# Two sample state products in two halves of the array at once, decay moved into mask and group norm, another planner setting

## The chip, the cores and the metric

The kernel runs as one program on all eight cores of one Trainium2 chip. Each core has TensorE (PE in the profile, with its weight loads as PEld), VectorE (DVE), ScalarE (ACT), GpSimd (POOL) and the queues that issue transfers (SP among them). No core talks to another: each takes one sequence of the prompt and sixteen of the 128 decoding sequences. The time is that of the slowest core, in microseconds of the device.

## The reference

One inference step of a two-layer trunk. Layer 0 mixes by retention, layer 1 by sliding-window attention, and each is followed by a SwiGLU block. What the change touches is retention, one chunk at a time:

```python
scores = jnp.einsum('bihd,bjhd->bhij', q, k) * decay   # decay[i, j] = gamma_h ** (i - j) for i >= j
o = jnp.einsum('bhij,bjhe->bihe', scores, v)
q_dec = q * jnp.exp((idx + 1.0)[:, None] * lg[None, :])[None, :, :, None]
o = o + jnp.einsum('bihd,bhde->bihe', q_dec, S)
k_dec = k * jnp.exp((C - 1.0 - idx)[:, None] * lg[None, :])[None, :, :, None]
S_new = jnp.exp(C * lg)[None, :, None, None] * S + jnp.einsum('bjhd,bjhe->bhde', k_dec, v)
...
o = rms_norm(o).reshape(B, T, hv)          # per-head group norm (no affine)
y = (jax.nn.silu(g.astype(F32)) * o).astype(h.dtype) @ w_out
```

There are 4 heads, with 256 key and 512 value channels. The prompt has 2048 tokens in chunks of 128 and starts from a state of zero; each decoding sequence ("sample") has 4 tokens and brings a state of 256 x 512 per head, which is read, used, updated and written back. The group norm divides each row of `o` by its root mean square, so a factor on a whole row drops out of it but for the epsilon of 1e-6.

## The kernel before

Each core works on a prompt of 2048 tokens (16 tiles of 128) and on 16 samples with 4 tokens each, held together as 64 more rows. Four stages follow one another: retention, SwiGLU, attention, SwiGLU. Everything is bf16 on TensorE with sums in the eight PSUM banks of 512 float32 per partition.

**Retention** (`retention`, from line 905) loops over four heads; in a head over four strips of 512 tokens; in a strip over four chunks of 128. A strip begins with the projections of q and k (32 matmuls of 512 columns), their rotation by `rope` on VectorE through the two buffers `ta` and `tb`, and the gate projections. The first strip of a head also runs `sample_pre`, which does the same for the 64 sample rows, and opens the bank `osi`, pinned until the head ends, in which the output of the samples is summed. Each chunk then does two things side by side. For the prompt: transposes of k, the projection of v, the update of the state `Sf`, scores under the mask `decT`, the output from scores and from the decayed query `qd` times the old state `Sb`, group norm (`gn_elem`, with the reciprocal root in `rsq` on GpSimd), transposes of the gated rows (`gn_tr`) and the output projection (`gn_out`), which lags a chunk. And for one sample per chunk: its state comes in by a transfer of 512 KB, is copied to bf16 (`S0b`), is multiplied by the decayed query of that sample (`qpad`, 64 columns, zero but for the sample's own 4) into `osi`, and is updated by the product of `kpad` (the keys of that sample, the other rows masked to zero by `rowmask`) and `v_s`. Both products are pairs of 512-column matmuls, one for each half (hf) of the 256 key channels:

```python
for hf in range(2):
    self.mm(self.psf(osi)[0:NS, :], qpad[r][:, hf, :], S0b[:, hf, :], False, (b == NB - 1 and hf == 1),
            [qpk, "S0b"], osk)
...
for hf in range(2):
    self.mm(self.psf((ui[0], ui[1] + hf)), kpad[r][0:NS, hf * 128:(hf + 1) * 128], v_s[0:NS, :], True, True, [kpk, "v_s"], [uk[hf]])
```

**The order** isn't written out. Every operation of the whole program is recorded through helpers (`mm` at line 698, `tr` at 702, `act` at 708, `tt` at 715, `ts` at 719, `stt` at 725), so most instructions carry a helper's line in the profile. `schedule` then walks through modelled time: for each engine it looks at the first operations by program order, takes the one that could start earliest (the lowest in program order among equals), books its modelled duration and gives out PSUM banks. Three rules bind the banks. A tile may be opened only if it is at most `AHEAD` (12) places beyond the oldest one that has no bank yet. The last `RESERVE` (2) banks go only to that oldest one. And nothing that was recorded behind a pinned tile gets a bank before the pinned one has its own. The engines run the resulting lists in order, with semaphores between them.

## Time and profile before

| | |
|---|---|
| median of 3 runs | 2051.95 us (2050.99 to 2052.11) |
| the profiled execution | 2049.9 us |
| its span on the slowest core (core 5) | 2048.3 us |
| spans of the eight cores | 2038.8 to 2048.3 us |
| mean granted TensorE clock of the cores | 0.983 to 0.988 |
| busy: PE, DVE, ACT, POOL | 94%, 53%, 35%, 12% of the span |

The profile shows one execution on the slowest core. A matmul's duration in it is a latency, and successive ones overlap; what a stream of them takes is read from the distance of their starts. A form such as `64*128 64x512` is weights of 64 rows and 128 columns against 64 rows and 512 columns of data. TensorE's granted clock is given as a share of 2.4 GHz; its other level is 1.2 GHz.

### The profile page before, as it was taken

What the parts mean: (1) busy time and instruction counts of PE and PEld (TensorE: products, weight loads), DVE (VectorE), ACT (ScalarE), POOL (GpSimd) and SP (SyncE); (2) the same over time, 40 slices, a digit from 0 to 9 for tenths busy, and PEclk for the clock granted to TensorE, in tenths of its full rate; (3) what the DMA queues carried; (4) which work ended last, traced back from release to release, by engine and by line L of the source; (5) the groups of instructions that cost most, each with busy time, mean ns of one, the idle gap of its engine ahead of it and who ended that gap; (6) DMA issues with size and microseconds to landing.
All of it is one profiled execution on the core that took longest, in us unless ns stands there. A gap on an engine that the chain in (4) does not pass through costs nothing.

```text
span 2048.3 us, 29990 instructions; the slowest of 8 cores (2038.8 to 2048.3 us)
## 1 busy us (share of the span) xinstructions
PE 1933.2 (94%) x10858; PEld 883.7 (43%) x10858; DVE 1095.2 (53%) x1599; ACT 721.0 (35%) x1177; POOL 251.8 (12%) x463
## 2 busy tenths in 40 slices
PE   4989999999989999999999998898989999999998
PEld 2434444444434444444444444444444444444444
DVE  3677767766667864334334466655653333333444
ACT  2655444444436661111111155655654111111111
POOL 2211100101101120000000014223221000000000
PEclk9999999999999999999999999999999999999999
DMA  9935633833653271544023224000064040330213
GB/s 185 202 120 133 149 123 104 170 101 104 142 140 103 94 147 20 79 63 62 8 39 49 29 32 62 1 1 4 1 85 55 10 63 9 54 49 14 32 42 129
DMA packets 104255, 154.18 MB, mean 75 GB/s; under 512 B 6384, under 2 KB 57072, under 8 KB 104048
## 3 DMA queue, kind: packets, MB, share of 16 engines
q0 software_dynamic: 59920, 59.91, 21.6%
q1 hardware_dynamic: 44192, 92.36, 14.1%
q8 instruction: 90, 1.47, 0.3%
q14 instruction: 53, 0.43, 0.1%
HBM read 167.47 MB, written 48.76 MB: 106 GB/s over the span
## 4 chain that ended last, share of the span: by engine, by line
PE 86%; ACT 4%; DVE 3%; issue 3%; DMA 2%; POOL 1%; DVEq 0%; ACTq 0%; POOLq 0%; SPq 0%
PE PS L698 83%; ACT R L708 4%; PE PS L702 3%; DVE R L715 2%; DVE R L725 1%; DMA R<-w_ret_in 1%; DMA R<-w_ffn_in 1%; POOL R L715 1%; DMA R<-xp 0%; DMA R<-ck 0%; POOL R L719 0%; ACT L708 0%; POOL R L199 0%; DVEq L520 0%; DVE R L732 0%
## 5 line engine op out<-in xcount | busy, mean ns | idle before, releaser
L698 PE MATMUL PS<-R 128*128 128x512 bf16 (+6 forms) x9576 | 1870.8, 352 | 66.6 <-ACT R L708 28.2
L698 PEld LDWEIGHTS PS<-R 128*128 128x128 bf16 (+2 forms) x9576 | 804.4, 99 | 1047.0 <-issue 255.0
L715 DVE TENSOR_TENSOR R<-R,PS 128x1024 f32<-128x1024 f32 (+3 forms) x509 | 479.6, 949 | 661.5 <-PE PS L698 636.1
L708 ACT ACTIVATE R<-PS 128x512 bf16<-128x512 f32 (+7 forms) x666 | 406.5, 624 | 1147.4 <-PE PS L698 1020.9
L708 ACT ACTIVATE R<-R 128x1024 bf16<-128x1024 f32 (+4 forms) x298 | 287.2, 974 | 142.6 <-DVE R L715 41.5
L715 DVE TENSOR_TENSOR R<-PS,R 128x128 bf16<-128x128 f32 (+8 forms) x270 | 178.1, 681 | 124.7 <-PE PS L702 54.9
L725 DVE SCALAR_TENSOR_TENSOR R<-PS,R 128x512 f32<-128x512 f32 (+2 forms) x228 | 140.1, 638 | 60.5 <-PE PS L698 30.0
L715 POOL TENSOR_TENSOR R<-R 128x1 f32<-128x1 f32 (+5 forms) x238 | 153.1, 651 | 113.0 <-DVE R L715 91.1
L725 DVE SCALAR_TENSOR_TENSOR R<-R,PS 128x1024 f32<-128x1024 f32 x128 | 152.5, 1216 | 19.2 <-PE PS L698 15.7
L702 PE MATMUL PS<-R 128*128 128x128 bf16 (+1 forms) x1282 | 119.6, 225 | 42.5 <-ACT R L708 27.5
L702 PEld LDWEIGHTS PS<-R 128*128 128x128 bf16 (+1 forms) x1282 | 87.2, 100 | 111.1 <-issue 90.4
L715 DVE TENSOR_TENSOR R<-R 128x512 bf16<-128x512 f32 (+6 forms) x206 | 106.2, 543 | 26.1 <-PE PS L698 11.8
L719 POOL TENSOR_SCALAR R<-R 128x1 f32<-128x1 f32 (+1 forms) x136 | 30.5, 224 | 667.3 <-ACT R L708 666.0
L199 POOL DMA_DIRECT2D R<-w_ffn_in x24 | 21.7, 906 | 629.3 <-PE PS L698 603.3
L735 DVE MEMSET R<- 128x8 bf16 (+6 forms) x81 | 12.1, 151 | 47.8 <-PE PS L698 45.4
L708 ACT ACTIVATE R<-PS,R 128x256 bf16<-128x256 bf16 (+1 forms) x68 | 31.8, 469 | 13.9 <-PE PS L702 13.8
L738 DVE TENSOR_REDUCE R<-R 128x20 f32<-128x1280 bf16 (+1 forms) x17 | 25.1, 1475 | 0.0
L199 POOL DMA_DIRECT2D R<-w_ffn_out x12 | 9.2, 764 | 101.0 <-DMA R<-w_ffn_in 59.1
L199 POOL DMA_DIRECT2D R<-w_ret_in x16 | 14.8, 926 | 49.0 <-PE PS L698 32.6
L719 DVE TENSOR_SCALAR R<-R 64x256 bf16<-64x256 bf16 x64 | 17.3, 275 | 4.0 <-ACT R L708 3.0
L708 ACT ACT_TABLE_LOAD x9 | 11.5, 1283 | 16.1 <-DMA R<-xp 8.5
L708 ACT ACTIVATION_READ_ACCUMULATOR R<-PS 128x1 f32 (+1 forms) x68 | 13.3, 195 | 0.0
(18 smaller groups left out, 53.3 us busy)
## 6 DMA issues: line engine op xcount, KB each, us to landing
R<-state SPq DMA_DIRECT2D x64, 512.0 KB, 3.9
ss_out<-R SPq DMA_DIRECT2D x64, 512.0 KB, 2.9
R<-w_ffn_in POOLq DMA_DIRECT2D x16, 1024.0 KB, 13.3
R<-xp SPq DMA_DIRECT2D x16, 512.0 KB, 12.2
R<-w_ret_in POOLq DMA_DIRECT2D x8, 1024.0 KB, 9.8
R<-w_ffn_out POOLq DMA_DIRECT2D x8, 1024.0 KB, 12.1
yp<-R SPq DMA_DIRECT2D x16, 512.0 KB, 3.3
R<-w_ffn_in POOLq DMA_DIRECT2D x8, 768.0 KB, 10.8
```

What stands on the lines that cost most here:

```text
L199: return e.dma_start(out=out, in_=in_, **kw)
L698: return self.P.op("pe", lambda e: e.matmul(real(out), lhsT=lhsT, rhs=rhs, start=start, stop=stop), reads, writes, dur=max(0.029, self._fs ...
L702: return self.P.op("pe", lambda e: e.transpose(out=real(out), in_=in_, identity=ident), reads, writes, dur=0.06)
L708: return self.P.op("act", lambda e: e.activation(out=real(out), in_=real(in_), func=func, **kw), reads, writes, dur=(0.38 if "accum_out" i ...
L715: return self.P.op(eng, lambda e: e.tensor_tensor(out=out, in0=real(in0), in1=real(in1), op=op), reads, writes, dur=self._vd(out, eng))
L719: return self.P.op(eng, lambda e: e.tensor_scalar(out=out, in0=real(in0), scalar1=s1, scalar2=None, op0=op0), reads, writes, dur=self._vd( ...
L725: return self.P.op(eng, lambda e: e.scalar_tensor_tensor(out=out, in0=real(in0), scalar=scalar, in1=real(in1), op0=op0, op1=op1), reads, w ...
L735: return self.P.op(eng, lambda e: e.memset(ap, val), (), writes, dur=0.1 + self._fsz(ap) / 2000.0)
L738: return self.P.op("dve", lambda e: e.tensor_reduce(out=out, in_=in_, axis=AX.X, op=op), reads, writes, dur=0.12 + self._fsz(in_) / 900.0)
```

## The change

*Sample products.* The product with `qpad` now writes its first half (hf 0) to partitions 0 to 63 of `osi` and its second to 64 to 127, so that the two matmuls use different columns of the array and each half is summed by itself. At the end of the head the upper part is copied into `ta` and the lower added to it, and the group norm of the samples reads `ta`. The update with `kpad` takes, for each half, only the 32 rows in which the sample's keys stand; for the second half keys and values lie swapped by 32 rows (`vs2`, `ktok_s`), so that the two matmuls use different rows of the array. `rowmask` gets a column for each half, and the masking becomes a tensor-tensor operation. `sample_pre` has the copies for the swapped layout.

*Decay.* `qd` and its table `qrow` are gone: the plain query is multiplied by the state, the masks `decT` and `sdec` hold the decay of the key alone, and the row factor that is missing is made up in the group norm, by an epsilon for each row (`epsc`).

*Planner.* `RESERVE` is 1 in place of 2, tiles recorded in retention may open 24 places ahead in place of 12, 0.095 us is booked when two successive PE instructions differ in form, the pairs are booked at half their time each (`par=2`), and a transpose at 0.057 in place of 0.06 us. `RESERVE`, the booking of forms and that of transposes act on the whole program.

```diff
-RESERVE = 2
+RESERVE = 1
+FORM_SW = 0.095
 AHEAD = 12
+AHEAD_RET = 24
...
-                        if vb.vid > held or place.get(vb.vid, 0) > oldest[0] + AHEAD:
+                        if vb.vid > held or place.get(vb.vid, 0) > oldest[0] + vb.ahead:
...
+            if e == "pe":
+                if o.form and last_form[0] and o.form != last_form[0]:
+                    st += FORM_SW
+                last_form[0] = o.form
...
-        decT[:, h, :] = np.where(diff >= 0, np.exp(np.maximum(diff, 0.0) * lg[h]), 0.0)
+        decT[:, h, :] = np.where(diff >= 0, np.exp(-(i[:, None] + 1.0) * lg[h]), 0.0)
...
+        epsc[:, h] = EPS * np.exp(-2.0 * (i + 1.0) * lg[h])
+        epsc[:NS, RH + h] = EPS * np.exp(-2.0 * (tt + 1.0) * lg[h])
...
+    def mm(self, out, lhsT, rhs, start, stop, reads, writes, par=1):
+        o = self.P.op("pe", lambda e: e.matmul(real(out), lhsT=lhsT, rhs=rhs, start=start, stop=stop), reads, writes,
+                      dur=max(0.029, self._fsz(out) * 0.000422) / par)
+        o.form = (lhsT.shape[0] + 31) // 32 * 1000 + (self._fsz(lhsT) + 31) // 32
+        return o
...
-    def rsq(self, out, in_, n, keys):
-        self.ts(in_, in_, EPS, None, ALU.add, None, keys, keys, eng="pool")
+    def rsq(self, out, in_, n, keys, eps=EPS, ekeys=()):
+        self.ts(in_, in_, eps, None, ALU.add, None, keys + list(ekeys), keys, eng="pool")
...
-            P.dma("sp", qrow, c["c_qrow"][:, h, :], slot="c3", writes=["qrow"])
...
+                P.dma("sp", epsc, c["c_epsc"][:, :], slot="c3", writes=["epsc"])
...
-                self.tt(qd_s, qr_s, qrow[:, 128:128 + NS].unsqueeze(1).broadcast_to([128, 2, NS]), ALU.mult, ["qr_s", "qrow"], ["qd_s"])
                 bi, bk = proj_tm(f"rv{h}", NS, SEQ, st_keys)
-                self.act(v_s[0:NS, :], self.psf(bi)[0:NS, :], AF.Copy, bk, ["v_s"])
+                self.act(vs2[0:NS, 0, :], self.psf(bi)[0:NS, :], AF.Copy, bk, ["vs2"])
+                for j in range(2):
+                    self.act(vs2[32 * j:32 * j + 32, 1, :], self.psf(bi)[32 - 32 * j:64 - 32 * j, :], AF.Copy, bk, ["vs2"])
...
-                self.act(ktok_s[0:NS, :], pb[0:NS, 0:2, :].rearrange("p a b -> p (a b)"), AF.Copy, tk + ["kcol"], ["ktok_s"],
-                         scale=kcol[0:NS, RH + h:RH + h + 1])
+                self.act(ktok_s[0:NS, 0:128], pb[0:NS, 0, :], AF.Copy, tk + ["kcol"], ["ktok_s"], scale=kcol[0:NS, RH + h:RH + h + 1])
+                for j in range(2):
+                    self.act(ktok_s[32 * j:32 * j + 32, 128:256], pb[32 - 32 * j:64 - 32 * j, 1, :], AF.Copy, tk + ["kcol"], ["ktok_s"],
+                             scale=kcol[32 - 32 * j:64 - 32 * j, RH + h:RH + h + 1])
...
-                    self.cp(qpad[r][:, :, 4 * b:4 * b + 4], qd_s[:, :, 4 * b:4 * b + 4], ["qd_s"], [qpk])
-                    self.ts(kpad[r][0:NS, :], ktok_s[0:NS, :], rowmask[0:NS, b:b + 1], None, ALU.mult, None, ["ktok_s", "rowmask"], [kpk])
+                    self.cp(qpad[r][:, :, 4 * b:4 * b + 4], qr_s[:, :, 4 * b:4 * b + 4], ["qr_s"], [qpk])
+                    self.tt(kpad[r][0:NS, :].rearrange("p (a b) -> p a b", a=2), ktok_s[0:NS, :].rearrange("p (a b) -> p a b", a=2),
+                            rowmask[0:NS, b, :].unsqueeze(2).broadcast_to([NS, 2, 128]), ALU.mult, ["ktok_s", "rowmask"], [kpk])
...
                     for hf in range(2):
-                        self.mm(self.psf(osi)[0:NS, :], qpad[r][:, hf, :], S0b[:, hf, :], False, (b == NB - 1 and hf == 1),
-                                [qpk, "S0b"], osk)
+                        self.mm(self.psf(osi)[64 * hf:64 * hf + 64, :], qpad[r][:, hf, :], S0b[:, hf, :], hf == 1 and b == 0, (b == NB - 1),
+                                [qpk, "S0b"], osk, par=2)
...
                     for hf in range(2):
-                        self.mm(self.psf((ui[0], ui[1] + hf)), kpad[r][0:NS, hf * 128:(hf + 1) * 128], v_s[0:NS, :], True, True, [kpk, "v_s"], [uk[hf]])
+                        rg = 32 * ((b // 8 + hf) % 2)
+                        self.mm(self.psf((ui[0], ui[1] + hf)), kpad[r][rg:rg + 32, hf * 128:(hf + 1) * 128], vs2[rg:rg + 32, hf, :], True, True,
+                                [kpk, "vs2"], [uk[hf]], par=2)
...
-                    self.tt(qdb, qb[:, :, c0:c0 + 128], qrow[:, 0:128].unsqueeze(1).broadcast_to([128, 2, 128]), ALU.mult,
-                            [qbk, "qrow"], [qdk])
...
-                        self.mm(self.psf(oi), qdb[:, hf, :], Sb[:, hf, :], False, hf == 1, [qdk, "Sb"], ok_)
+                        self.mm(self.psf(oi), qb[:, hf, c0:c0 + 128], Sb[:, hf, :], False, hf == 1, [qbk, "Sb"], ok_)
...
-            gn_elem(NS, osi, osk, sg_s, "sg_s")
+            self.act(ta[0:NS, :], self.psf(osi)[64:128, :], AF.Copy, osk, ["ta"])
+            self.tt(ta[0:NS, :], ta[0:NS, :], self.psf(osi)[0:NS, :], ALU.add, ["ta"] + osk, ["ta"])
+            gn_elem(NS, None, ["ta"], sg_s, "sg_s", RH + h, src=ta[0:NS, :])
...
+            self.ahead = AHEAD_RET
             self.retention(nn(1))
+            self.ahead = AHEAD
```

## Rows read from the trace of the kernel before

**Rows 1.** The page: busy time by engine, and slices of TensorE.

```profile
PE 1933.2 (94%) x10858; PEld 883.7 (43%) x10858; DVE 1095.2 (53%) x1599; ACT 721.0 (35%) x1177; POOL 251.8 (12%) x463
...
PE   4989999999989999999999998898989999999998
```

**Rows 2.** Busy time by stage: stretch, length, busy (count) by engine, clock, DMA.

```profile
60.00:755.00 695.00, 656.29 (x3462) 285.88 (x3462) 493.41 (x829) 354.19 (x594) 93.15 (x206) 0.99 0.50 129
755.00:1200.00 445.00, 444.51 (x2359) 205.44 (x2357) 178.57 (x204) 70.93 (x127) 20.77 (x35) 1.00 0.33 49
1200.00:1575.00 375.00, 334.52 (x2414) 162.66 (x2412) 216.54 (x313) 215.47 (x316) 109.19 (x174) 0.94 0.18 25
```

**Rows 3.** Chain of waits, 60 to 755 us: shares by engine and line.

```profile
by line: PE PS L698 78.4%; PE PS L702 4.7%; issue 4.6%; DVE R L725 4.1%; DVE R L715 3.5%; ACT R L708 3.3%; POOL R L715 0.6%; POOL R L719 0.3%; DVEq L520 0.2%; DVE R L735 0.1%; POOL R L199 0.1%; ACTq L520 0.1%; POOLq L520 0.0%; DVE R L719 0.
```

**Rows 4.** Waits of PE, 60 to 755 us: total us, times, longest.

```profile
PE PS L698 <- ACT R L708: 11.0, 18, 0.9
PE PS L698 <- DVE R L725: 9.0, 15, 1.5
```

**Rows 5.** Chain of waits, 224 to 250 us: start, us, what.

```profile
224.89 17.14 PE PS L698 x105
...
243.43 3.46 PE PS L698 x16
```

**Rows 6.** PE by form, 60 to 755 us: count, busy us, mean ns.

```profile
L698 PE MATMUL PS<-R 128*128 128x512 bf16 x2297 | 531.2, 381 | 21.9 <-ACT R L708 9.6 <-DVE R L725 8.3 <-DVE R L715 3.3
...
L698 PE MATMUL PS<-R 128*64 128x512 bf16 x198 | 55.9, 389 | 1.2 <-ACT R L708 0.8
L698 PE MATMUL PS<-R 64*128 64x512 bf16 x127 | 39.3, 383 | 3.3 <-DVE R L715 1.9 <-DVE R L725 0.7 <-DVE R L735 0.3
```

**Rows 7.** Weight loads in order of time, 302 to 310 us (retention).

```profile
305.28 0.11 PEld L698 LDWEIGHTS PS<-R 64*128 64x128 bf16 x2 [0.42 <-issue]
305.81 0.55 PEld L698 LDWEIGHTS PS<-R 128*128 128x128 bf16 x4 [0.42 <-issue]
306.78 0.14 PEld L698 LDWEIGHTS PS<-R 128*64 128x64 bf16 x2 [0.42 <-issue]
307.33 0.33 PEld L698 LDWEIGHTS PS<-R 128*128 128x128 bf16 x3 [0.41 <-issue]
```

**Rows 8.** Weight loads in order of time, 1311 to 1316 us (attention).

```profile
1314.54 0.10 PEld L698 LDWEIGHTS PS<-R 64*128 64x128 bf16 x2
1314.86 0.11 PEld L698 LDWEIGHTS PS<-R 128*128 128x128 bf16 x2 [0.23 <-issue]
```

**Rows 9.** PE by form, 1548.5 to 1548.9 us (attention of the samples).

```profile
L698 PE MATMUL PS<-R 128*64 128x16 bf16 x16 | 0.4, 179 | 0.0
...
L698 PE MATMUL PS<-R 128*64 128x128 bf16 x2 | 0.2, 223 | 0.0
```

**Rows 10.** DVE by form, 60 to 755 us: count, busy us, mean ns.

```profile
L715 DVE TENSOR_TENSOR R<-R 128x512 bf16<-128x512 f32 x60 | 41.4, 690 | 4.8 <-DVE R L725 0.5
...
L715 DVE TENSOR_TENSOR R<-R 128x256 bf16<-128x256 bf16 x62 | 25.9, 418 | 12.2 <-PE PS L698 11.8
...
L719 DVE TENSOR_SCALAR R<-R 64x256 bf16<-64x256 bf16 x62 | 16.8, 275 | 2.4 <-ACT R L708 1.3 <-PE PS L698 0.9
```

**Rows 11.** ACT by form, 560 to 600 us.

```profile
L708 ACT ACTIVATE R<-PS 64x512 bf16<-64x512 f32 x3 | 1.8, 591 | 3.3 <-PE PS L698 3.3
```

**Rows 12.** Chain of waits, 560 to 600 us: start, us, what.

```profile
572.95 0.06 DVE R L725
...
576.45 0.73 DVE R L725
...
588.88 0.30 PE PS L702 x2
```

**Rows 13.** Waits of PE, 1200 to 1575 us.

```profile
PE PS L698 <- ACT R L708: 16.5, 30, 1.3
```

**Rows 14.** DVE by form, 1200 to 1575 us.

```profile
L715 DVE TENSOR_TENSOR R<-R,PS 128x1024 f32<-128x1024 f32 x28 | 33.9, 1221 | 59.8 <-PE PS L698 47.2 <-PE PS L702 12.3
```

More of the change, by code:

```diff
@@ L62, in __init__ @@
         self.st = 0.0
+        self.form = 0
         self.know = None
@@ L589, in build_consts @@
     for h in range(RH):
-        sdec[:, h, :] = np.where(same & (dd >= 0), np.exp(np.maximum(dd, 0.0) * lg[h]), 0.0)
+        sdec[:, h, :] = np.where(same & (dd >= 0), np.exp(-(tj[:, None] + 1.0) * lg[h]), 0.0)
     c["c_sdec"] = sdec
-    cm = (np.arange(NB)[:, None] == bj[None, :]).astype(np.float32)
-    c["c_colmask"] = np.broadcast_to(cm[None], (128, NB, NS)).astype(np.float32).copy()
-    c["c_rowmask"] = (bj[:, None] == np.arange(NB)[None, :]).astype(np.float32)
+    c["c_rowmask"] = np.stack([np.roll(bj[:, None] == np.arange(NB)[None, :], 32 * k_, axis=0) for k_ in range(2)], -1).astype(np.float32)
     c["c_ident"] = np.eye(128, dtype=np.float32)
@@ L746, in bank @@
         vb = VBank(vid, n, pin)
+        vb.ahead = self.ahead
         self.P.vb_of[vid] = vb
@@ L914, in retention @@
         kr = [A(f"kr{i}", [2, 512], BF16) for i in range(2)]
-        qd = [A(f"qd{i}", [2, 128], BF16) for i in range(2)]
         ta = A("ta", [512], F32); tb = A("tb", [512], F32)
@@ L1522, in build @@
         self.init_psum()
+        self.ahead = AHEAD
         self.X = self.alloc("Xbuf", [NT + 1, D], F32)
```

49 lines of the change are left out of this document (24 added, 25 removed).

## The prediction

> **What bounds the kernel now.** I read the page from the top: busy time of the engines, then the slices. TensorE is busy for 94% of the span, VectorE for about half [rows 1]; but that average hides four stages, so the second view is busy time by stage [rows 2]. The reader is to see that the two SwiGLU stages (755 to 1200 us is the first) leave TensorE 0.5 us idle in 445, while retention (60 to 755 us) leaves 39 us of 695 and attention (1200 to 1575 us) 40 us of 375. The change edits retention and the planner of the order, so the third view is the chain of waits in 60 to 755 us [rows 3]: its two PE lines hold 83% of the time, the lines of VectorE, ScalarE and GpSimd about 12%, "issue" 5%. Retention is bound by the number of matmuls that TensorE has to stream, with short waits between. The fourth view says for whom it waits there: ScalarE and VectorE, some 0.6 us at a time (11.0 us in 18 waits) [rows 4].
>
> How much of the 695 us is streaming? Sixteen back-to-back 512-column matmuls take 3.46 us, 0.216 us each [rows 5]. In the stage 2297 + 198 + 127 matmuls of 512 columns were issued [rows 6]: 2622 x 0.216 = 566 us. The durations of about 0.38 us in those rows are latencies that overlap; the spacing is what counts.
>
> **The change, part by part.**
>
> *The sample's state products.* Each of 64 steps (16 samples, 4 heads) has two pairs of 512-column matmuls: qpad against the state (64 weight columns) and kpad against v (64 rows). Each uses half of the array. Weight loads show what a pair costs, because they can't run ahead over a change of array form: the kpad pair loads at 305.28 and the next form at 305.81, 0.53 us; the qpad pair at 306.78 and the next at 307.33, 0.55 us [rows 7]. Two streams are 2 x 0.216 = 0.43, so about 0.10 us is the change of form. Attention already has what the change builds: its score products put two 64-row halves in different rows of the array. There a pair loads at 1314.54 and the next form at 1314.86, 0.32 us [rows 8] = one stream of 0.216 plus the same 0.10. So the two row halves run at once, and the change of form stays as dear. A kpad pair should save 0.53 - 0.32 = 0.21 us. The change uses 32 rows in place of 64, which no row shows; between nothing saved and 0.21 I take 0.21, since the neighbouring row differs only in that. For column halves the nearest rows are in the attention of the samples: two 128-column matmuls of 0.223 us each cover 0.2 us together, where one after the other would be 0.054 (a quarter of 0.216) + 0.223 = 0.28, and sixteen of 16 columns cover 0.4 us [rows 9]. No row has column halves with 512 columns; bounds are 0 (one after the other) and 0.22 us. I take 0.21, as the rows at hand overlap. Sum: 64 x (0.21 + 0.21) = 26.9 us off TensorE's stream, with bounds of 0 and 27.5. Pairs were adjacent before and become ready together, so I count no added changes of form.
>
> The trace's row halves overlap to within 0.01 us of full. The Trainium skill, page "TensorE: Matmul & The Clock Gate", section "Part 3: Packing small matmuls — row/col tiling", gives less: three column tiles 2.38 times as fast and four row tiles 3.07 times, that is 0.77 to 0.79 of full overlap. By that figure a pair would cost some 0.27 in place of 0.22 us and the sum fall by about 7 us; it stays inside my range, and the measured row decides.
>
> How much of 26.9 us arrives? Where the chain runs through other engines, a faster TensorE only waits longer. With 83% of the chain on PE [rows 3] I take 0.83 x 26.9 = 22 us.
>
> *Query decay.* 64 multiplications of a 128x256 tile leave VectorE (0.418 us each, 26.8 us in all), and one small one per head. The kpad mask goes from a tensor-scalar of 0.275 us to a tensor-tensor; its nearest row is the 256-element one of 0.418, so 64 x 0.143 = 9 us more [rows 10]. VectorE nets some 15 us less of its 493 [rows 2]. In the interior that is hidden under TensorE; it is worth nothing there. The decayed mask costs nothing (same operation, other constants), and the group norm's epsilon becomes a column operand of the same GpSimd instruction: between 0 and 0.1 us on 68 of them, beside other work; I take 0. One load of a table per head goes away from SP's queue, one small one comes once; what is behind them there only moves up: 0.
>
> *Added work per head.* Two more copies of v in ScalarE (0.591 us is the 64x512 row; partitions don't change the length), three ktok copies for one, and at the end a copy of 64x512 from PSUM and an addition on VectorE (0.690 us by the 128x512 row) [rows 10, 11]. That is about 2.2 us of ScalarE per head, 9 us in all, in an engine busy 354 of 695 us [rows 2]. It is hidden but at the head boundaries. There it matters: the sum goes into buffer ta, which the next head's rope also writes, so rope now waits for the old head's sample norm. In the last boundary the chain runs through VectorE from 572.95 to 588.88 us [rows 12]: rope, then the sample's projections, then the first pinned bank, behind which no chunk may open a bank. Rope's first half (four operations of some 0.69 us, 2.7 us) ran there before the sample's norm product at 576.45; now it comes after it, and the norm itself ends 0.59 + 0.69 us later. I put 3 us against 1.1 us (two of 0.418 and the small one) that the dropped multiplications give back: +2 us. In the boundary at 225 us the chain is TensorE for 17.14 us [rows 5], and rope was after the norm already: 0. Bounds for all three: -3 (only the relief) and +12 (rope, copy and addition exposed each time).
>
> *The planner.* One bank less is kept back (one instead of two), in retention a tile may be opened 24 instead of 12 places ahead, and 0.095 us is booked for each change of form, which agrees with the 0.10 of [rows 7]; it is booked after an instruction is chosen, so it doesn't make the planner prefer like forms. A different order of everything follows, and it can't be read from the trace. What it can win is the waiting: named waits of ScalarE on one line alone are 11.0 us in retention [rows 4] and 16.5 us in attention [rows 13]; TensorE idles 39 and 40 us. Typical is a wait of half a microsecond for an eviction where no other matmul was open; one more bank and a longer reach supply one. Bounds: a quarter of retention's idle more (+10) and three quarters less (-30); I take a quarter less, -10, and 0 for attention. The granted clock, 0.99 and 0.94 on average in the two stages [rows 2], goes with it: lost clock is 0.01 x 695 = 7 us and 0.06 x 375 = 22 us of stage time, part of it in idle time, and where the idle falls anew decides some microseconds of it either way. SwiGLU has 0.5 us to win [rows 2]: 0.
>
> **Sum:** -22 + 2 - 10 = -30 us. The profiled execution took 2049.9 us (span 2048.3 plus 1.6), so it should become 2020; it lies 2 us below the median of 2051.95, and against that the sum is 2022 us.
>
> **Rivals.**
> *The order improves more.* Full 27 us arrive, retention's waits halve (-20) and attention gains 8: 1997 us. For it: both stages idle about 40 us on short waits. Against: a wait for an eviction that was just issued can't be filled when all banks hold such tiles.
> *Given back in waits.* The pairs overlap, but steps become bound by ScalarE and VectorE, and boundaries grow by 10: 27 - 17 = 10 us, 2042 us. For it: 12% of the chain on other engines. Against: VectorE's work falls too, by 15 / 64 = 0.24 us a step.
> *Column halves don't overlap* at 512 columns, since both stream 128 rows: 11 - 2 + 10 = 19 us, 2033 us. Against: [rows 9].
> *The change doesn't do what it says*: the planner puts other matmuls between the halves. Each split pair loses 0.21 us and pays two more changes of form (0.20); 68 of 128 split pairs eat the gain. All halves ready together speaks against it: 2052 us.
> *Slower:* with one bank kept back, a one-bank tile sits in the bank beside the last, and a two-bank tile of attention, whose turn is oldest, has to wait for a neighbour to be evicted, 1.2 us of a 128x1024 tile [rows 14]. It decides from some 25 such waits (30 us); at 33 it gives 2062 us. Against: attention has about a hundred two-bank tiles, and most one-bank tiles clear sooner.
>
> **How the numbers follow.** Forecast 0.64; more order 0.12; given back 0.10, of which 0.02 within 4 us of no change; columns serial 0.05; split 0.03; slower 0.06. The predicted time is the forecast's, 2022. The range from 2001 to 2040 leaves out most of the first rival and the ends of the others. What can be told from no change is 0.2%, 4 us: faster 0.64 + 0.12 + 0.08 + 0.05 = 0.89, same 0.02 + 0.03 = 0.05, slower 0.06.
>
> **What would show it.** In the changed profile the kpad and qpad pairs should start within hundredths of a microsecond of each other, with 0.32 us to the next form; about 27 us less streaming in retention; the 128x256 multiplications gone from VectorE; retention ending near 725 us and SwiGLU as long as before. It would be wrong if pairs are spaced by 0.2 us, if idle time of TensorE in retention rises above 39 us, if the boundaries stretch beyond 20 us, or if attention's 375 us change by more than 10.

## The result

The changed kernel takes 2039.52 us (median; 2034.24 to 2041.36), and the kernel before 2050.99 us on the same chip: ratio 0.9944, 95% interval 0.9933 to 0.9955. The time fell by 11.5 us; 30 were forecast. Some executions of these kernels show a lower granted clock on one die or both and take some per cent longer; the ratios here leave them out. The profiled execution of after took 2040.87 us, its span is 2039.1 us.

### The profile after

The page of after, in the places of [rows 1] (this trace lacks 189 of the 10858 matmul records):

```profile
PE 1898.8 (93%) x10669; PEld 878.3 (43%) x10858; DVE 1084.5 (53%) x1535; ACT 733.5 (36%) x1199; POOL 254.8 (12%) x463
...
PE   4889999999989989999999998998988999999998
```

The views that follow are of core 5, whose records are complete and which also stood in the rows of before. It was the slowest core before (2048.3 us) and is the quickest now (2025.8 us), so its gain is larger than the kernel's; where totals count, medians over the cores are taken. First the busy time by stage, to be held against [rows 2] (stretch, length, busy time and count by engine, clock, DMA):

```profile
60.00:752.50 692.50, 639.31 (x3485) 284.61 (x3485) 482.20 (x771) 366.85 (x615) 97.90 (x206) 0.99 0.50 130
752.50:1197.50 445.00, 443.07 (x2342) 203.94 (x2341) 179.21 (x203) 67.73 (x123) 20.39 (x34) 1.00 0.31 45
1197.50:1557.00 359.50, 326.34 (x2431) 159.88 (x2430) 218.62 (x314) 219.35 (x320) 108.71 (x176) 0.99 0.18 26
```

In retention TensorE is busy for 17 us less (639 for 656) and idle for 53 us where it was 39: the stage is hardly shorter. Attention is, by 15 us on this core, with the granted clock at 0.99 where it was 0.94. SwiGLU stays at 445 us.

The stage borders in these rows are chosen by eye, so for the comparisons below a mark is used: the moment when SP issues the transfer `ks<-ck`, which stands at a fixed place of the program behind retention. On core 5 it went from 846.96 to

```profile
842.40 0.68 SPq L203 DMA_DIRECT2D ks<-ck  x1
```

Medians over the eight cores of each profiled execution, in us: the mark (retention and the first groups of SwiGLU) and the time from it to the first store of the result (the rest of the first SwiGLU, attention, and the second SwiGLU up to its first finished rows):

```
                    mark    mark to first store
before             845.8    1141.0
after              841.1    1131.6
e2 planner only    847.1    1132.2
e3 no pairs        839.9    1128.8
e4 own buffer      829.0    1128.2
```

So 4.7 us of the gain come from retention, where 30 were forecast, and about 9 from attention, where none was. SwiGLU has no part in it: the second one, from near its start (the 2450th matmul before the end) to the first store, takes 413 us before and 414 after (median of the six cores with complete records).

**Do the pairs overlap?** Weight loads of after in order of time, as in [rows 7] (start, us, what):

```profile
449.56 0.11 PEld L705 LDWEIGHTS PS<-R 128*64 128x64 bf16 x2 [0.42 <-issue]
449.89 0.09 PEld L705 LDWEIGHTS PS<-R 32*128 32x128 bf16 x2 [0.23 <-issue]
450.21 0.11 PEld L705 LDWEIGHTS PS<-R 128*128 128x128 bf16 x2 [0.23 <-issue]
```

A column pair loads at 449.56 and the next form at 449.89, 0.33 us; a row pair is followed after 0.32 us. Before it was 0.55 and 0.53. The stream is thus shorter by 64 x (0.22 + 0.21) = 27.5 us; on this core 57 of the 64 column pairs start together and 7 are split, which takes off some 1.5 us. The forecast of 26.9 us holds, for column halves of 512 columns too.

**Who waits for whom.** The chain of waits in 60 to 752.5 us by line, against [rows 3]:

```profile
by line: PE PS L705 71.1%; DVE R L736 5.9%; issue 4.6%; PE PS L711 4.2%; ACT R L719 3.4%; DVE R L726 3.2%; DMA ss_out<-R 2.7%; DMA R<-state 2.3%; POOL R L726 0.9%; SPq L203 0.6%; POOL R L730 0.5%; POOL R L203 0.2%; DVEq L529 0.2%; POOLq L52
```

The PE share fell from 83 to 75%; what came in is, at 5%, the samples' states on their way out and in, and a little VectorE (from 8 to 9%). The two long transfers of a state at the last head's end (10.7 us out, 11.1 us in) stand in the chain on four of the eight cores of after, and on one of before. The four cores with them reach the mark at 841 us and the four without at 842 (medians), so nothing shows that they cost time. TensorE's waits in the same stretch, against [rows 4] (who waits for whom: total us, times, longest):

```profile
PE PS L705 <- DVE R L726: 10.9, 17, 2.1
PE PS L705 <- DVE R L736: 9.9, 17, 1.5
PE PS L711 <- DVE R L726: 7.8, 3, 6.8
PE PS L705 <- ACT R L719: 7.5, 14, 1.3
PE PS L711 <- ACT R L719: 5.6, 8, 1.4
PE PS L711 <- DVE R L736: 5.0, 11, 1.2
```

ScalarE's share has not grown; the waits for VectorE have (L726 is `tt`, L736 `stt`). All rows of this view add up to 36.8 us before and 51.2 us after. And one wait alone is 6.8 us long.

**That one wait.** TensorE around the third head's end (start, us, what, idle before it):

```profile
573.33 2.46 PE L705 MATMUL PS<-R 128*64 128x512 bf16 x24 [0.87 <-ACT R L719]
582.64 0.39 PE L711 MATMUL PS<-R 128*64 128x128 bf16 x2 [6.85 <-DVE R L726]
```

and VectorE in the same microseconds:

```profile
566.24 0.68 DVE L726 TENSOR_TENSOR R<-R,PS 64x512 f32<-64x512 f32 x1 [0.59 <-ACT R L719]
569.35 0.74 DVE L736 SCALAR_TENSOR_TENSOR R<-R 64x512 bf16<-64x512 f32 x1 [2.43 <-POOL R L726]
570.20 0.69 DVE L736 SCALAR_TENSOR_TENSOR R<-PS,R 128x512 f32<-128x512 f32 x1
570.99 0.69 DVE L726 TENSOR_TENSOR R<-R 128x512 bf16<-128x512 f32 x1
...
582.27 0.23 DVE L726 TENSOR_TENSOR R<-R 128x64 bf16<-128x64 f32 x1
```

At 566.24 the two halves are added into `ta`. VectorE then stands for 2.43 us until the square on ScalarE and the root on GpSimd are done, multiplies at 569.35, and only then, with `ta` free, starts eleven of the twelve operations that rotate the next head's q and k, and then the sample's; the transposes of TensorE wait for the last of these at 582.27. Before, this wait was 2.35 us, and four of the twelve operations ran ahead of the norm [rows 12]:

```profile
588.88 0.28 PE L702 MATMUL PS<-R 128*64 128x128 bf16 x2 [2.35 <-DVE R L715]
```

VectorE by form in retention, against [rows 10]: the row of 62 multiplications of 128x256 is gone, and the mask is now

```profile
L726 DVE TENSOR_TENSOR R<-R 64x256 bf16<-64x256 bf16 x63 | 25.6, 410 | 7.3 <-ACT R L719 4.9 <-PE PS L705 2.2
```

### The profile page after: what moved, and what is told of

It reads as the page before. It is cut to its first block, busy times and chain, and to the rows that moved or that the text cites. A ratio compares the mean times of both kernels' runs of the same rounds, so it can differ in the third digit from the quotient of the medians.

```text
span 2039.1 us, 29781 instructions; the slowest of 8 cores (2025.8 to 2039.1 us)
## 1 busy us (share of the span) xinstructions
PE 1898.8 (93%) x10669; PEld 878.3 (43%) x10858; DVE 1084.5 (53%) x1535; ACT 733.5 (36%) x1199; POOL 254.8 (12%) x463
## 4 chain that ended last, share of the span: by engine, by line
PE 82%; DVE 5%; issue 4%; ACT 4%; DMA 2%; POOL 1%; another core or an unknown queue 0%; DVEq 0%; ACTq 0%; POOLq 0%
PE PS L705 79%; ACT R L719 4%; DVE R L726 3%; PE PS L711 3%; DVE R L736 2%; DMA R<-w_ret_in 2%; POOL R L726 1%; DMA R<-w_ffn_in 1%; POOL R L730 0%; POOL R L203 0%; DVEq L529 0%; ACT L719 0%; DVE R L749 0%; DVE R L743 0%
## 5 line engine op out<-in xcount | busy, mean ns | idle before, releaser
L705 PE MATMUL PS<-R 128*128 128x512 bf16 (+5 forms) x9387 | 1829.9, 351 | 84.2 <-ACT R L719 24.0
L726 DVE TENSOR_TENSOR R<-R,PS 128x1024 f32<-128x1024 f32 (+3 forms) x513 | 482.1, 947 | 679.5 <-PE PS L705 640.8
L719 ACT ACTIVATE R<-PS 128x512 bf16<-128x512 f32 (+7 forms) x674 | 411.2, 624 | 1115.2 <-PE PS L705 990.3
L719 ACT ACTIVATE R<-R 128x1024 bf16<-128x1024 f32 (+3 forms) x302 | 289.6, 970 | 152.8 <-DVE R L726 67.5
L726 DVE TENSOR_TENSOR R<-PS,R 128x128 bf16<-128x128 f32 (+8 forms) x270 | 178.4, 681 | 114.1 <-PE PS L711 60.1
L736 DVE SCALAR_TENSOR_TENSOR R<-PS,R 128x512 f32<-128x512 f32 (+2 forms) x224 | 137.2, 637 | 62.8 <-POOL R L726 31.3
L711 PE MATMUL PS<-R 128*128 128x128 bf16 (+1 forms) x1282 | 119.3, 223 | 50.1 <-ACT R L719 26.9
L726 POOL TENSOR_TENSOR R<-R 128x1 f32<-128x1 f32 (+5 forms) x238 | 149.9, 638 | 113.6 <-DVE R L726 91.7
L736 DVE SCALAR_TENSOR_TENSOR R<-R,PS 128x1024 f32<-128x1024 f32 x128 | 153.3, 1215 | 14.9 <-PE PS L705 9.0
L726 DVE TENSOR_TENSOR R<-R 128x512 bf16<-128x512 f32 (+6 forms) x202 | 107.1, 547 | 33.2 <-ACT R L719 17.3
L730 POOL TENSOR_SCALAR R<-R 128x1 f32<-128x1 f32 (+1 forms) x136 | 36.6, 269 | 662.4 <-ACT R L719 661.3
L719 ACT ACTIVATE R<-PS,R 128x256 bf16<-128x256 bf16 (+2 forms) x76 | 34.4, 453 | 18.7 <-PE PS L711 17.8
L719 ACT ACT_TABLE_LOAD x11 | 14.1, 1283 | 11.5 <-DMA R<-xp 7.8
L719 ACT ACTIVATION_READ_ACCUMULATOR R<-R 128x1 f32 (+1 forms) x72 | 13.5, 188 | 0.0
L719 ACT ACTIVATION_READ_ACCUMULATOR R<-PS 128x1 f32 x64 | 12.6, 197 | 0.0
```

Of the source, the lines that this page charges most:

```text
L705: o = self.P.op("pe", lambda e: e.matmul(real(out), lhsT=lhsT, rhs=rhs, start=start, stop=stop), reads, writes, dur=max(0.029, self._fsz(o ...
L711: o = self.P.op("pe", lambda e: e.transpose(out=real(out), in_=in_, identity=ident), reads, writes, dur=0.057)
L719: return self.P.op("act", lambda e: e.activation(out=real(out), in_=real(in_), func=func, **kw), reads, writes, dur=(0.38 if "accum_out" i ...
L726: return self.P.op(eng, lambda e: e.tensor_tensor(out=out, in0=real(in0), in1=real(in1), op=op), reads, writes, dur=self._vd(out, eng))
L730: return self.P.op(eng, lambda e: e.tensor_scalar(out=out, in0=real(in0), scalar1=s1, scalar2=None, op0=op0), reads, writes, dur=self._vd( ...
L736: return self.P.op(eng, lambda e: e.scalar_tensor_tensor(out=out, in0=real(in0), scalar=scalar, in1=real(in1), op0=op0, op1=op1), reads, w ...
```

## The experiments

The expectations weigh four theories. A: the pairs work, but the tie through `ta` eats the gain. B: the planner's new settings cost time. C: TensorE, being faster, waits in every step, above all where VectorE empties PSUM banks. D, from e5 on: the tie costs only where the planner's order is unlucky. Ratios are to the kernel before, whose median is 2050.6 us for e1 to e4 and 2049.9 us for e5 to e8.

### Taking the parts apart

**e1, the pairs and the decay under the old planner.**

```diff
-RESERVE = 1
-FORM_SW = 0.095
-AHEAD_RET = 24
+RESERVE = 2
+FORM_SW = 0.0
+AHEAD_RET = 12
...
- dur=0.057
+ dur=0.06
```

> The changed kernel with the planner as it was (two banks kept back, 12 places ahead, no booking of forms, transposes at 0.06 us); pairs and decay as changed. Theory A (rope's wait for the sample sum in ta at a head boundary ate the gain, the planner's order is neutral): like the changed kernel, 2037 to 2043 us. Theory B (the new planner settings cost time and hide the pairs' gain): 2051 - 22 = 2029 us or less. Theory C (the pairs' gain is lost in waits of every step): 2040 us and idle time of TensorE up in every head.

Measured: 2062.09 us, ratio 1.0067 (1.0055 to 1.0080). Slower than before, and outside the bands of all three theories; the mark is at 857.0, 11 us later than before. Under this planner fewer pairs hold together: 18 of the 128 are split, 7 in after, and up to the mark TensorE changes form 300 times (268 in after, 274 before). By the distances above that is some 5 us, an estimate. TensorE's idle time from 60 us to the mark is 62 us, for 54 in after and 40 before (medians of eight cores). Why the old order waits so much is not shown.

**e2, the kernel before under the new planner.** The planner's half of the diff alone.

> The kernel before with only the planner's new settings (one bank kept back, 24 places ahead in retention, 0.095 us booked per change of form, transposes at 0.057 us); products and decay as before. The prediction's planner term was -10 us: 2041 us. Theory A: about 2051 us, neutral. Theory B: slower than before, 2055 us or more, with the loss in the same places as in the changed kernel (first head, end of retention).

Measured: 2043.52 us, 0.9971 (0.9959 to 0.9984). The gain is 6 us, in attention (1132.2 for 1141.0); there is none in retention (mark 847.1 for 845.8). Over all kernels of the study this holds: with the old settings the second number is 1140.9 (e1) and 1140.7 (e7), with the new ones 1127 to 1134 but for e6 (1138.8). e8, which takes back the bank alone, has 1133.1 and so keeps 8 of the 13 us by which e4 is shorter than before: most of the gain does not need the bank. Which of the other settings makes it is not shown, and e6, which has them all, gains 2 us only.

What goes with the gain is the granted clock. TensorE's time at 1.2 GHz between the mark and the first store, and its idle time there, from the records of each trace (medians of eight cores, us):

```
                       before     e1     e7     e6  after     e2     e3     e4
mark to first store    1141.0 1140.9 1140.7 1138.8 1131.6 1132.2 1128.8 1128.2
of it at 1.2 GHz           46     41     43     39     22     26     24     26
of it idle                 41     45     41     38     36     35     34     33
```

The cores of one kernel differ in the same way: of the six cores of before with complete records, two stood at 1.2 GHz for 34 us of attention (from the 4700th to the 2450th matmul before the end) and took 340 and 342 us for it; the other four stood there for 48 to 51 us and took 347 or 348. So most of the 9 us fits with the clock (half of 24 us is 12), and up to 5 with idle time. Why one order keeps the clock up and another does not, no run shows.

**e3, decay and planner without the pairs.** The products as before, `v_s` for `vs2`, no sum at the end.

> The changed kernel with the sample products as they were (one after the other, one bank half, no sum through ta, no swapped copies); decay in mask and group norm and the planner's settings as changed. The difference to e2 is what moving the decay is worth: nothing by the prediction. The difference to the changed kernel is what the pairs bring with all that they need: 11 us by theory A (27 less rope's wait and lost steps), 22 us or more by theory B, so 2050 us by A and 2062 us by B.

Measured: 2035.78 us, 0.9931 (0.9918 to 0.9945). Without the pairs the kernel is not slower than with them: so either the pairs are worth nothing, or something that came with them takes as much. Against e2 it is 8 us faster, 7 of them in retention by the mark (839.9 for 847.1). The decay is what differs, but the order differs with it.

**e4, the sum in a buffer of its own.**

```diff
-            self.act(ta[0:NS, :], self.psf(osi)[64:128, :], AF.Copy, osk, ["ta"])
-            self.tt(ta[0:NS, :], ta[0:NS, :], self.psf(osi)[0:NS, :], ALU.add, ["ta"] + osk, ["ta"])
+            self.act(osum[0:NS, :], self.psf(osi)[64:128, :], AF.Copy, osk, ["osum"])
+            self.tt(osum[0:NS, :], osum[0:NS, :], self.psf(osi)[0:NS, :], ALU.add, ["osum"] + osk, ["osum"])
```

> The changed kernel, but the sum of the two halves of the sample output goes into a buffer of its own (bf16, since no room is left for float32), so that the next head's rope no longer waits for the old head's sample norm. Theory A: TensorE's idle 6.9 us at the third head boundary shrinks to the 2.5 us of before, the boundary gets some 5 us shorter and the whole 2031 to 2035 us. Theories B and C: no more than 2 us, 2038 to 2041 us.

Measured: 2023.24 us, 0.9871 (0.9855 to 0.9886), 15 us under after and below the band of theory A: faster than either kernel, and within 2 us of the forecast for the change. Retention is shorter by 17 us by the mark (829.0). At the third head's end TensorE now waits as little as before:

```profile
578.86 0.27 PE L711 MATMUL PS<-R 128*64 128x128 bf16 x2 [2.31 <-DVE R L726]
```

**e5, the tie alone.** e3 with the sample's output copied to `ta` and multiplied there by 1.0.

```diff
+            self.act(ta[0:NS, :], self.psf(osi)[0:NS, :], AF.Copy, osk, ["ta"])
+            self.ts(ta[0:NS, :], ta[0:NS, :], 1.0, None, ALU.mult, None, ["ta"], ["ta"])
```

> e3 (sample products one after the other, decay and planner as changed), plus the one thing that e4 took away: at the end of a head the sample output is copied into ta and passed once through VectorE there (a multiplication by 1.0 in place of the addition), and the sample norm reads ta. Theory A (rope's wait for ta is what cost 16 us between e4 and the changed kernel): 5 to 16 us above e3, 2041 to 2052 us, with TensorE idle at the third head boundary. Theory D (the wait only costs where the order drawn for the pairs is unlucky): within 3 us of e3, 2033 to 2039 us.

Measured: 2039.45 us, 0.9947 (0.9935 to 0.9960), 3.7 us above e3. That lies between the bands of theories A and D, and the intervals of the two kernels overlap. Its wait at the third head's end is 4.10 us, where e3 has none.

**e6, row halves alone.** The product with `qpad` as before, no sum.

> The changed kernel with only the kpad pair in two row halves; the qpad product is one after the other on partitions 0 to 63 as before, so no sum at the head's end and no use of ta there. Half of the saved streaming (13 us). If half of the stream saved arrives, as between e3 and e4 (13 of 26 us): 6 us below e3, 2030 us. If the pairs' loss is in the added copies and the sum for the column halves: 13 us below e3, 2023 us, as fast as e4. If waits take all: 2036 us.

Measured: 2037.21 us, 0.9944 (0.9931 to 0.9956). Its mark is 829.2, as good as e4's, with half the saving in stream; it loses that in attention, where it stands at 1.2 GHz for 39 us of the time in the table above. Neither is explained by the stream.

**e7, e4 under the old planner, and e8, e4 with two banks kept back.**

> e4 (own buffer for the sum, pairs, decay) with the planner as it was before. Theory A (ta is the cause of the loss in e1): e1 was 2062 us; without rope's wait 2062 - 16 = 2046 us or less; by the parts (decay 8, pairs 12 off 2051 us) 2031 us. If the old settings suit the pairs badly whatever ta does: 2050 us or more.

Measured: 2051.30 us, 1.0008 (0.9999 to 1.0018), mark 846.4: the third case of the expectation. Under the old planner, pairs and decay gain nothing without the tie and lose 14 us with it (e1). The own buffer is worth 12 us there and 15 us under the new planner, each in orders of its own.

```diff
-RESERVE = 1
+RESERVE = 2
```

> e4 with two banks kept back for the oldest tile in place of one; reach of 24 places and the booking of forms stay. If the bank is what the planner's settings win (attention 5 to 9 us shorter in every run that has them): attention as long as before and 2030 us or more. If it is the booking of forms or the reach: 2023 us.

Measured: 2042.17 us, 0.9964 (0.9951 to 0.9976). One bank more to open makes 19 us with the pairs in place. Attention is 5 us longer than in e4 and 8 shorter than before, so neither case of the expectation holds. The loss in retention fits theory C, but each of these kernels has an order of its own.

### How much an order is worth by itself

In this group the ratios are less sure, as the intervals show.

**e9, the mask twice on VectorE** (e4 with 26 us more there) **and e10, the mask on GpSimd** (26 us less).

> The kernel of e4 with the row-mask multiplication of the keys written twice, one after the other on VectorE: 64 instructions of 128x256 more, about 64 x 0.41 = 26 us of VectorE time in retention, nothing else changed but the order that the planner makes with them. If retention is limited by VectorE freeing PSUM banks, TensorE's waits for banks grow and the kernel takes at least 8 us more than e4: 2031 to 2045 us. If VectorE has slack there, as the prediction assumed when it costed the decay at nothing, the time stays at e4's 2023 within 4 us.

Measured: ratio 1.0006 (0.9964 to 1.0048), some 28 us above e4.

> The kernel of e4 with the row-mask multiplication of the keys on GpSimd instead of VectorE: 64 instructions, about 26 us, leave VectorE in retention. If VectorE's evacuation is what limits retention, and GpSimd is quick enough for the product not to wait for the mask, 5 to 10 us less than e4: 2013 to 2018 us. If VectorE has slack, no gain: 2021 to 2027 us; if GpSimd's multiplication is late for the products, more than that, and the waits of TensorE for the masked keys show it.

Measured: 0.9943 (0.9904 to 0.9982), not below e4 but 15 us above it. One direction speaks for theory C, the other against it.

**e11 and e12, e4 and after with transposes booked at 0.058 us.** The same instructions in another order.

```diff
- dur=0.057
+ dur=0.058
```

> The kernel of e4 with transposes booked by the planner at 0.058 us instead of 0.057: the same instructions in another order. It measures how much of any difference between two of these kernels the order alone can make. If the gain of e4 comes from the halves and the free bank, 2018 to 2030 us; if it is a lucky order, above 2033 us, as far as the changed kernel.

Measured: 0.9892 (0.9849 to 0.9935), 4 us above e4 and inside the first band.

> The changed kernel with transposes booked at 0.058 us instead of 0.057: the same instructions in another order. If the sum through ta costs what lies between the changed kernel and e4 by its coupling, 2033 to 2046 us; if the changed kernel has an unlucky order, it comes down to e4's 2023 us or near it, under 2030.

Measured: 0.9911 (0.9864 to 0.9958), 7 us under after and between the two bands. The marks are 832.6 and 841.8, where e4 and after have 829.0 and 841.1: the two stay apart by 9 us in retention. In the whole time they are 4 us apart, less than the intervals. At the third head's end e11 waits for 2.31 us and e12 for 6.84: the long wait comes with the tie, not with one chance order.

### With the order held fixed

The kernel is planned as it stands, and the instructions are then issued in that order and in those PSUM banks with one thing changed. Lines of these kernels are shifted: 754, 756 and 757 are `mm`, 760 and 764 `tr`, 775 and 779 `tt`, 785 and 789 `stt`.

**f1 and f2, the pairs undone on TensorE** in after's order and in e4's: the first half of each pair is issued twice.

```diff
+            if again and REC:
+                e.matmul(real(out), lhsT=lhsT, rhs=rhs, start=start, stop=stop and start)
             return e.matmul(real(out), lhsT=lhsT, rhs=rhs, start=start, stop=stop)
```

> The changed kernel in its own order and banks, but the first half of each of the 128 pairs is issued twice in a row, so that TensorE streams as long for a product as before the change (0.42 us); the sample tile's output then counts one half of its product twice and isn't the reference's. If the saved stream arrives in the end time of this order, 20 to 26 us more than the changed kernel: about 2060 to 2066. If TensorE only waits for VectorE's banks in the time saved, 5 to 12 us more: about 2045 to 2052.

Measured: 2054.12 us, 1.0017 (1.0007 to 1.0027), so 0.0073 or 15 us above after (3 us either way).

> The same repetition of the first halves in the kernel of e4 (sum in a buffer of its own), in e4's order and banks; the sample tile's output isn't the reference's either. If the stream arrives, 20 to 26 us more than e4: 2043 to 2049. If VectorE's banks absorb it, 5 to 12 us more: 2028 to 2035.

Measured: 2038.62 us, 0.9936 (0.9918 to 0.9954), 0.0065 or 13 us above e4 (5 us either way). Weight loads of f1 show that the pairs cost again what they did before:

```profile
303.58 0.11 PEld L756 LDWEIGHTS PS<-R 128*64 128x64 bf16 x1 [0.42 <-issue]
303.58 0.13 PEld L757 LDWEIGHTS PS<-R 128*64 128x64 bf16 x2
304.13 0.09 PEld L756 LDWEIGHTS PS<-R 32*128 32x128 bf16 x1 [0.41 <-issue]
304.13 0.10 PEld L757 LDWEIGHTS PS<-R 32*128 32x128 bf16 x2
304.66 0.10 PEld L757 LDWEIGHTS PS<-R 128*128 128x128 bf16 x1 [0.42 <-issue]
```

Of the 27 us put back, 15 and 13 reach the end time (13 and 16 by the marks, 854.1 and 845.0), between the two cases of the expectations. The waits of TensorE took up most of the rest: all rows of that view add up to 39.9 us in f1 and 51.2 in after, to 31.9 in f2 and 40.0 in e4. They are spread: of the 11 us between f1 and after, 3.8 are waits for ScalarE, 3.3 for `stt`, 2.4 for `tt` and 1.8 for the clearing of `qpad`; of the 8 us between f2 and e4 it is 1.7, 3.6, 0.8 and 2.1.

**f3, the tie removed in after's order.** Planned with the sum in `ta`, issued with it in `osum`.

> The changed kernel in its own order and banks, with the sum of the halves in a bf16 buffer of its own instead of ta, so that only the waits on ta fall away. If the tie through ta is what lies between the changed kernel and e4, 10 to 16 us less than the changed kernel: 2023 to 2030. If it was the planner's order, 0 to 5 us less: 2034 to 2040.

Measured: 2036.02 us, 0.9928 (0.9911 to 0.9946), 0.0016 or 3 us under after, with intervals that overlap; mark 839.4. Against e4, which has the same instructions and buffers, 12 us are left (0.0057), 10 by the marks. And the long wait is still there:

```profile
584.69 0.39 PE L760 MATMUL PS<-R 128*64 128x128 bf16 x2 [6.83 <-DVE R L775]
```

The planner that knew of the tie had to put the rotations behind the norm, and in VectorE's queue they stay there when the tie is gone.

**f4, the mask twice on VectorE, and g2, the mask on GpSimd, in e4's order.**

```diff
 # f4, right behind the mask, where the recorded order is played back
+                    if REC:
+                        self.tt(kpad[r][0:NS, :].rearrange("p (a b) -> p a b", a=2), ktok_s[0:NS, :].rearrange("p (a b) -> p a b", a=2),
+                                rowmask[0:NS, b, :].unsqueeze(2).broadcast_to([NS, 2, 128]), ALU.mult, ["ktok_s", "rowmask"], [kpk])
...
 # g2
-                            ALU.mult, ["ktok_s", "rowmask"], [kpk])
+                            ALU.mult, ["ktok_s", "rowmask"], [kpk], eng="pool" if REC else "dve")
```

> The kernel of e4 in its own order and banks, each row-mask multiplication on VectorE issued a second time right behind the first: 64 instructions, about 26 us of VectorE more. If VectorE limits retention, 15 to 26 us more than e4: 2038 to 2049. If it has slack, under 5 us more: 2023 to 2028. e9, in another order, took some 25 us more.

Measured: 2027.29 us, 0.9886 (0.9870 to 0.9902), 3 us above e4.

> The kernel of e4 in its own order and banks, with the row-mask multiplications issued on GpSimd instead of VectorE, 26 us off VectorE. By f4, which put the same on top for 3 us, 0 to 4 us less than e4: 2019 to 2023. If the average load of VectorE counts (a), 8 us less or more: under 2015. If GpSimd is late with the masks, more than e4.

Measured: 2023.13 us, 0.9877 (0.9857 to 0.9896), 1 us above e4. Busy time in retention of e4, f4 and g2 (DVE is the third of the engines):

```profile
60.00:741.00 681.00, 638.80 (x3477) 283.88 (x3476) 484.29 (x771) 366.11 (x616) 99.51 (x212) 0.99 0.51 133
```

```profile
sum 685.70, PE 639.28 PEld 283.36 DVE 509.57 ACT 366.57 POOL 100.48; mean PE 639.28 PEld 283.36 DVE 509.57 ACT 366.57 POOL 100.48
```

```profile
sum 683.70, PE 638.47 PEld 283.46 DVE 463.91 ACT 364.75 POOL 137.09; mean PE 638.47 PEld 283.46 DVE 463.91 ACT 364.75 POOL 137.09
```

VectorE works 25 us more and 20 us less, and the time moves by 3 and by 1 us (the marks, 835.6 and 831.8, by 7 and 3). TensorE has no wait for GpSimd in g2, so late masks do not hide a gain. Theory C, as a load that fills VectorE, falls: taking 20 us off gains nothing. The 25 us between f4 and e9 (0.0120 of 2050), which issue the same instructions, are the order and its banks alone (9 us either way).

**g1, the update of the sample's state on half of the columns, in e4's order.**

```diff
-                    self.stt(S0v, S0v, g4[h], self.psf(ui, 2), ALU.mult, ALU.add, [s0k] + uk, [s0k])
+                    S0h = S0[r][:, :, 0:256]
+                    self.stt(S0h, S0h, g4[h], self.psf(ui, 2).rearrange("p (a b) -> p a b", a=2)[:, :, 0:256], ALU.mult, ALU.add, [s0k] + uk, [s0k])
```

> The kernel of e4 in its own order and banks, but the instruction that folds the product of the key pair into a sample's state works on half of the columns (128x512 instead of 128x1024); the other half of the sample states is left undone, so that output isn't the reference's. 64 instructions lose about 0.53 us each, 34 us of VectorE. If VectorE's queue at the pair's own banks takes the other half of the saved stream (b), 8 to 14 us less than e4: 2009 to 2015. If only the average load counts (a), about as much as the masks on GpSimd give: under 5 us, 2018 to 2023. Under (c) likewise 2020 to 2024.

Measured: 2015.68 us, 0.9841 (0.9824 to 0.9858), 0.0030 or 6 us under e4 (5 us either way), also by the mark (822.8). In the expectation (a) takes VectorE's average load as the limit and (b) its queue at the pair's own banks; (c) is not spelled out. The result falls between the bands of (a) and (b). TensorE's waits for `stt`, the helper behind the instruction that empties the pair's banks (also behind the prompt's own update and the norm), in e4:

```profile
PE PS L705 <- DVE R L736: 9.4, 18, 1.5
PE PS L711 <- DVE R L736: 6.3, 13, 1.2
```

in g2:

```profile
PE PS L754 <- DVE R L785: 9.5, 18, 1.5
PE PS L760 <- DVE R L785: 7.5, 13, 1.9
```

and in g1:

```profile
PE PS L760 <- DVE R L785: 5.6, 12, 1.2
PE PS L754 <- DVE R L785: 4.1, 13, 0.7
```

They go from 15.7 to 9.7 us in g1, by the 6 us that the time fell, and do not fall in g2, where VectorE lost 20 us elsewhere. By these two runs, how long VectorE takes over the two banks that a pair fills in 0.22 us counts for more than how much VectorE does. Whether it is these banks themselves, or what stands behind this instruction in VectorE's queue, the two runs don't part. The Trainium skill, page "TensorEngine Tiling (Array Packing)", section "Performance Considerations", says of this: "Tiling speeds up TensorE but not PSUM evacuation". g1 agrees and gives it a size here: 6 of the some 13 us that did not arrive. The other waits that f1 and f2 show, for ScalarE, `tt` and the clearing of `qpad`, were not taken away by any run.

## Why the prediction was wrong, step by step

Three terms of the sum -22 + 2 - 10 = -30 failed: the share of the saved stream that arrives, the price of the tie through `ta`, and the planner's gain in retention.

```
step                         forecast   shown by               measured
stream of the pairs             -26.9   spacing of loads      -26
  of it in the end time           -22   f1, f2 (fixed order)  -15, -13
decay off VectorE                   0   never alone            g2 +1, e3 to e2 -8
tie through ta, direct             +2   f3 (fixed order)       +3, within noise
planner, retention                -10   e2 (mark)              +1
planner, attention                  0   e2, after              -9
order that came with the tie        -   f3 against e4         +10 to +12
```

**The stream** was right, in mechanism and size, and for column halves, where no row existed, the guess from short rows held. The speedups that the Trainium skill gives for three and four tiles ("TensorE: Matmul & The Clock Gate", "Part 3: Packing small matmuls — row/col tiling"), taken over to two, would have made 0.27 us of a pair, an estimate. The loads show less, 0.32 or 0.33 us to the next form with the 0.10 of the change in it; no run here has three or four tiles.

**The share that arrives** is the first term that was mis-sized. I took the share of TensorE in the chain, 0.83 [rows 3]. At a fixed order 15 and 13 of 27 us arrive, 0.5 to 0.55. The chain tells who was last before; it doesn't tell how little behind the others were. With a step of a chunk shorter by 0.43 us, TensorE waits more for VectorE and ScalarE, which is the mechanism of the rival "given back in waits". Its test was named in the prediction: idle time of TensorE in retention above 39 us. It is 53. That the rival's 10 us lie next to the measured 11.5 is luck: most of the measured gain is attention's, which the rival left as it was.

**The decay** at nothing is neither shown nor refuted. In g2, 20 us less of other work on VectorE gain nothing, which speaks for it. e3 stands 8 us under e2, which speaks against it, but these two have orders of their own, and no run moved the decay in a fixed order. VectorE's relief in retention came to 11 us on core 5 (493.4 to 482.2), where 15 were put.

**The boundary** was seen and named (the sum in `ta`, the rotation behind the sample's norm, the last boundary), and its direct price of 2 us agrees with f3's 3, which noise could hide. What was missed, and is the second term, is that the tie also binds the planner: with it, eleven of twelve operations of the rotation go behind a norm that first waits 2.4 us for GpSimd, and TensorE stands 6.85 us in after, 6.84 in e12, and 2.31 in e4 and e11. On every core of after the granted clock fell to 1.2 GHz within this wait, 2.8 to 5.0 us before its end, and stayed there for 4.1 to 6.6 us behind it. In e4 it fell 1.1 to 1.9 us behind the shorter wait and stayed for 3.4. The difference of 4.5 us of waiting and half of some 2 us is 5 to 6 of the 10 to 12 us, an estimate. The rest is not placed: f3's other waits for `tt` are some 3 us longer than e4's, and up to the mark f3 stands at 1.2 GHz for 31 us and e4 for 22. The bound of +12 for all boundaries held this, but the value taken didn't.

**The planner** is the third term. By e2 its settings bring nothing in retention and 9 us in attention, so that -10 is nearly right in sum, by luck. For attention I had put 0 although the idle time was as large there [rows 2] and the named waits larger [rows 13], and of the 22 us of lost clock I had written that the new order "decides some microseconds of it either way". It is there that the gain came, with 22 us at 1.2 GHz for 46. No single number for the planner holds either. With the pairs in place the same settings shorten retention by 16 and 17 us by the marks (e1 to after, e7 to e4), and the pairs and the decay under the old ones cost 14 us (e1) or bring nothing (e7). The sum took the parts as independent, and they are not.

Taken together, -15 for the pairs, -14 for decay and planner by e3, +3 for the tie and +12 for the order are -14, against -11.5 measured; since the parts don't add, this is a check of size and no proof. The forecast's -30 is nearly what e4 does (-27), the same change without the tie, but not by the forecast's steps: there too 13 us of the stream arrive and 13 us come from attention.

**What stays open.** Whether the 14 us of e3 hold a lucky order (e12, another order of after, is some 7 us faster than after by its ratio, within a wide interval). Whether the bank that is no longer kept back is worth the 19 us between e8 and e4 at a fixed order: no order can be kept when banks change, so this wasn't tried. Why the pairs lose under the old planner (e1, e7). And why some orders leave attention at 1.2 GHz for half the time of others.

## What to carry to other kernels

A stream that is shortened by t doesn't give back t times the engine's share of the chain: look at what empties the banks it fills. Here, where that takes 1.2 us and the fill 0.22, half of t arrived. Where a list scheduler makes the order, give every temporary that crosses a stage border a buffer of its own before you judge a change, and compare variants at a fixed order: the same instructions differed by 4 to 25 us in two orders, up to twice what the change was worth. Look at the granted clock in every stage, also in those that the change leaves alone.

## What was not expected of the hardware

Two column halves of 512 columns overlap as fully as row halves (0.33 us to the next form against 0.32), and a change of form costs the same after them. In an idle time of TensorE of 6.85 us the granted clock fell to 1.2 GHz and stood there for 10.2 us on seven of eight cores (6.8 on the other), about half of it behind the idle time. Behind one of 2.31 us it stood there for 3.4 us on all eight cores of e4; behind the 2.33 to 2.35 us of before for 3.4 or 6.8 us on six cores and not at all on two. GpSimd's 64 masks, 38 us of its time in retention (137.1 against 99.5 in the rows above) for some 20 of VectorE's, cost nothing at a fixed order.
